# Adding the attention band mask in VectorE's row maximum instead of by mask matmuls

### Which function is being tuned?

```python
mask = (k_pos[:, None, :] >= 0) & (diff >= 0) & (diff <= WINDOW)      # WINDOW = 128

def attend_with_sinks(q, k, v, mask, sinks):
    s = jnp.einsum('...qkgd,...skd->...kgqs', q, k).astype(jnp.float32) * (HEAD_DIM ** -0.5)
    s = jnp.where(mask, s, -jnp.inf)
    sink = sinks.astype(jnp.float32).reshape(N_KV_HEADS, GROUP, 1, 1)
    m = jnp.maximum(s.max(-1, keepdims=True), sink)
    p = jnp.exp(s - m)
    denom = p.sum(-1, keepdims=True) + jnp.exp(sink - m)
    return jnp.einsum('...kgqs,...skd->...qkgd', (p / denom).astype(v.dtype), v)

q, k, v, glu = jnp.split(x @ w_in + b_in, ...)           # projection, D_MODEL 2048
attn = swa_prompt(q, k, v)                                # as above, blocks of 128
conv = silu(layer_norm(depthwise_conv31(glu)))            # 1024 channels
x = layer_norm(ALPHA * x + concat(attn, conv) @ w_out + b_out)
x = layer_norm(ALPHA * x + conv_ffn(x))                   # D_FF 5504
```

### What was edited?

The two mask matmuls ahead of each pair's scores go, and with them the bf16 identity and its load. VectorE's row maximum becomes an instruction that adds the mask to the scores, writes the sum to `probs` in SBUF and takes the maximum: one for each 256 columns, eight per head step in place of four over 512. One small memset is put ahead of each pair. ScalarE's exponential reads `probs` in place.

```diff
                 for pair in range(2):
-                    for kv in range(N_KV):
-                        pe.matmul(S(2 * kv + pair), ident_b[:, :], mask[:, pair, :], start=True, stop=False, skip_group_check=True)
                     for r in (2 * pair, 2 * pair + 1):
                         for kv in range(N_KV):
                             o, c = slice(kv * HEAD, (kv + 1) * HEAD), (r % 2) * 256
                             mm = pe.matmul(S(2 * kv + pair)[:, c:c + 256], q_s[o, N_META + P * r:N_META + P * (r + 1)],
-                                           kT[o, P * r:P * r + 256], start=False, stop=True, skip_group_check=True)
+                                           kT[o, P * r:P * r + 256], start=True, stop=True)
                     mm.then_inc(scores_ready, 1)
...
-                            act.activation(probs[:, b, i * 256:(i + 1) * 256], S(b)[:, i * 256:(i + 1) * 256], ACT.Exp,
+                            act.activation(probs[:, b, i * 256:(i + 1) * 256], probs[:, b, i * 256:(i + 1) * 256], ACT.Exp,
                                            bias=soft[:, 2, 2 * b + i:2 * b + i + 1], scale=SCALE,
                                            accum_out=soft[:, 3, 2 * b + i:2 * b + i + 1])
...
                 dve.wait_ge(scores_ready, j * 2 + (pair + 1))
+                dve.memset(soft[:, 1, 14:15], 0.0)
                 for b in (pair, 2 + pair):
-                    st.did(dve.tensor_reduce(soft[:, 0, 2 * b:2 * b + 2], S(b).rearrange("p (a b) -> p a b", a=2), AX.X, ALU.max))
+                    for i in range(2):
+                        c = slice(i * 256, (i + 1) * 256)
+                        st.did(dve.tensor_tensor_reduce(probs[:, b, c], S(b)[:, c], mask[:, pair, c], 1.0, NEG, ALU.add, ALU.max,
+                                                        soft[:, 0, 2 * b + i:2 * b + i + 1]))
```

More of the change, by code:

```diff
@@ L220, in build @@
         ident = keep("ident", [P, P])
-        ident_b = keep("ident_b", [P, P], BF16)
         ones = keep("ones", [P, 3, P])
@@ L760, in _ @@
             pe.wait_ge(consts_set, 9)
-            pe.wait_ge(par_loaded, 64)
+            pe.wait_ge(par_loaded, 48)
             for i in range(5):
@@ L1118, in _ @@
             act.dma_start(mask[:, :, :], dram["mask"]).then_inc(par_loaded, 16)
-            act.dma_start(ident_b[:, :], dram["ident_b"]).then_inc(par_loaded, 16)
             act.dma_start(ident[:, :], dram["ident"]).then_inc(par_loaded, 16)
@@ L1128, in _ @@
             act.dma_start(mask_m[:, :], dram["mask_m"]).then_inc(att_loaded, 16)
-            act.wait_ge(par_loaded, 64)
+            act.wait_ge(par_loaded, 48)
             prep(4, 0)
@@ L1769, in _ @@
                 prep(n, n % 2)
-            dve.wait_ge(par_loaded, 64)
+            dve.wait_ge(par_loaded, 48)
             dve.wait_ge(half_used, LOOP_A)
@@ L1796, in head_step @@
                 prep(n + 7, 1)
-            per = TAPS + 1 + 4 + 2 * 2 + 2 + 2 + 2
+            per = TAPS + 1 + 8 + 2 * 2 + 2 + 2 + 2
             head_step(0, LOOP_A, True, first=True)
@@ L2712, in layouts @@
     arrays["ident"] = np.eye(P, dtype=np.float32)
-    arrays["ident_b"] = np.eye(P, dtype=np.float32).astype(bf16)
     arrays["k_hist"] = state_attn_k[0].reshape(DEC_B, WINDOW, kv).transpose(2, 0, 1)
```

### Where does the old version spend its time?

One profiled execution on the slowest core, in us unless ns is written; L12 is line 12 of the kernel. 1 busy time (PEld: TensorE's weight loads), 2 busy tenths in 40 slices (PEclk: granted clock), 3 DMA queues, 4 the chain that ended last, 5 costly groups with the idle time before them and its releaser, 6 DMA issues. The chain is left out here.

```text
span 2088.9 us, 42540 instructions
## 1 busy us (share of the span) xinstructions
PE 2006.9 (96%) x15629; PEld 1976.6 (95%) x15637; DVE 1660.5 (79%) x2510; ACT 1021.0 (49%) x1528; POOL 439.6 (21%) x554
## 2 busy tenths in 40 slices
PE   8999999899995999999999999999999999999995
PEld 8999999799995999999999999999999999999994
DVE  3788888757579777777777777777877889898897
ACT  4344445423466555545555455554545545444544
POOL 0112222120450222221222222121211121112212
PEclk9999999899998999999999999999999999999997
DMA  6322222112566767676776767677776898779962
GB/s 221 108 79 76 75 75 75 46 51 81 173 199 197 181 180 186 179 189 182 185 192 173 195 176 188 182 181 189 180 189 186 218 244 214 202 203 228 219 177 99
DMA packets 123222, 343.40 MB, mean 164 GB/s; under 512 B 14516, under 2 KB 25012, under 8 KB 123120
## 3 DMA queue, kind: packets, MB, share of 16 engines
q1 hardware_dynamic: 94176, 259.88, 38.7%
q0 software_dynamic: 27792, 80.19, 22.3%
q10 hardware_dynamic: 1152, 1.96, 0.3%
HBM read 313.55 MB, written 23.97 MB: 162 GB/s over the span
## 5 line engine op out<-in xcount | busy, mean ns | idle before, releaser
L963 PE MATMUL acc<-comb,w_hi 128*128 128x274 f32 x4816 | 926.5, 291 | 26.4 <-DVE comb L2050 18.0
L963 PEld LDWEIGHTS acc<-comb,w_hi 128*128 128x128 f32 x4816 | 763.6, 190 | 28.7 <-issue 12.3
L963 PE MATMUL acc<-comb,w_lo 128*128 128x274 f32 x2408 | 697.0, 289 | 0.0
L963 PEld LDWEIGHTS acc<-comb,w_lo 128*128 128x128 f32 x2408 | 460.4, 191 | 0.0
L1073 PE MATMUL acc<-comb,w_hi 128*128 128x272 f32 x2240 | 424.4, 288 | 3.6 <-DVE w_lo L2188 3.0
L1073 PEld LDWEIGHTS acc<-comb,w_hi 128*128 128x128 f32 x2240 | 352.3, 189 | 5.9 <-DVE w_lo L2188 3.6
L1073 PE MATMUL acc<-comb,w_lo 128*128 128x272 f32 x1120 | 323.3, 289 | 0.0
L1352 ACT ACTIVATE w_hi<-sum 128x1024 fp32r<-128x1024 f32 x172 | 182.4, 1060 | 223.7 <-PE acc L963 119.1
L2000 DVE TENSOR_TENSOR w_lo<-sum,w_hi 128x1024 fp32r<-128x1024 f32 x172 | 210.6, 1224 | 91.3 <-ACT w_hi L1352 88.2
L2000 DVE TENSOR_TENSOR w_lo<-raw_a,w_hi 128x1024 fp32r<-128x1024 f32 x127 | 155.2, 1222 | 104.0 <-ACT w_hi L1352 103.8
L1073 PEld LDWEIGHTS acc<-comb,w_lo 128*128 128x128 f32 x1120 | 210.8, 188 | 0.0
(11 more groups left out here) (284 smaller groups left out, 3230.3 us busy)
## 6 DMA issues: line engine op xcount, KB each, us to landing
raw_a<-w_up SPq DMA_DIRECT2D x127, 512.0 KB, 6.1
stage<-w_stream SPq DMA_DIRECT2D x90, 512.0 KB, 3.6
sum<-w_up POOLq DMA_DIRECT2D x89, 512.0 KB, 7.2
sum<-w_up SPq DMA_DIRECT2D x88, 512.0 KB, 3.6
d_a<-w_down SPq DMA_DIRECT2D x96, 320.0 KB, 4.7
act_spill<-prod_f SPq DMA_DIRECT2D x43, 272.0 KB, 6.6
d_s<-w_down SPq DMA_DIRECT2D x32, 320.0 KB, 4.2
d_s<-w_down POOLq DMA_DIRECT2D x32, 320.0 KB, 7.2
```

The lines of the kernel that those rows point to most:

```text
L963: mm = pe.matmul(bank(BANK_OF[j]), wt[:, k * P:(k + 1) * P], prod_comb(j, k, b), start=start and q == 0, stop=stop and q == 2, skip_group_ ...
```

### How fast was the old version?

| | |
|---|---|
| time, median of 3 | 2089.78 us |
| the profiled execution | 2090.49 us, span 2088.9 us |
| TensorE matmul busy | 2006.9 us, 96% |
| VectorE busy | 1660.5 us, 79% |
| ScalarE busy | 1021.0 us, 49% |
| GpSimd busy | 439.6 us, 21% |
| 130 to 370 us: TensorE busy in each 40 us | 39.9 to 40.0 us |
| 130 to 370 us: VectorE busy in each 40 us | 34.4 to 35.4 us |
| 370 to 410 us: TensorE, VectorE busy | 30.05, 31.57 us |

### What happened to the run time?

New time over old: 0.9962, so close to no change.

| | before | after |
|---|---|---|
| time, median of 6 runs each | 2089.76 us (2087.01 to 2090.99) | 2081.47 us (2080.03 to 2082.73) |
| the profiled execution's span | 2088.9 us | 2081.2 us |
| a head step, from the third head's scores to the fourth's | 44.66 us | 43.47 us |

The ratio after to before is 0.9962, 95% interval 0.9952 to 0.9971: 8.3 us faster, within about 6 to 10. The forecast was 2084.3 us.

What follows compares the result with a forecast made beforehand. TensorE was taken to bound seven of eight attention heads, the softmax the eighth. The terms -7.6 + 1.1 = -6.5 us, less some 1 us of gain for small waits, gave 2084.3 us, range 2081.0 to 2092.0.

Steps and rivals of the forecast that it cites:

- What goes from TensorE: Attention stage: four mask matmuls per head removed, 0.54 us per pair, 1.08 per head, 7.6 in seven heads; eighth gains nothing.
- What VectorE gets: Row maxima: eight passes over 256 columns, about 3.5 us, replace 2.56; with memsets of about 0.1, some 1.1 more per head.
- a gate instruction of 0.44 us: VectorE's two-operand passes reading PSUM over 280 and 248 columns, 0.89 us together; eight such passes were to cost about 3.5.
- The way to the other side: Combined instruction costs 0.2 us more: VectorE's 2.7 per head overruns the room by 1.4, giving 2094.7 us; slower overall 0.15.
- The room of 2.4 us: Sixth half-column: low weights ready at 228.14, TensorE starts at 230.57; shorter TensorE and VectorE each take 1.1, just holding.
- Some 1 us for small waits: Taken off the forecast gain of 6.5 us, for small waits expected where the room is gone.
- The eighth head loses VectorE's excess in full: Eighth head: maxima lie on the path, TensorE waits 6.87 us for the probabilities, so VectorE's extra 1.1 us is lost.

### Why was the prediction right in its mechanism, and too small?

The main cause: in the first seven heads of the attention stage TensorE worked without a gap, and the mask matmuls were 1.19 us of its time per head. The head step fell from 44.66 to 43.47 us. With the mask matmuls left out and nothing else changed it was 43.47 as well, and the kernel took 2079.95 us (ratio 0.9954, interval 0.9937 to 0.9971). With them put back under VectorE's new form it was 44.66 and the kernel took 2089.8 us (ratio 1.0). Neither the exponential's reads from SBUF nor the new row maximum brings anything.

Point by point:

- **What goes from TensorE: 1.08 us per head, 7.6 in seven.** Too small: 1.19, so 8.3. The prediction timed from the first mask load to the first score; the other 0.11 lies at the borders of the blocks. The starts of the projection blocks on either side (9.50 us apart before, 8.31 after) hold all of it.
- **What VectorE gets: 1.1 us more per head.** This is the step that failed most. It was 0.34: the maxima of a pair take 1.49 us where they took 1.32. The pass was sized from a gate instruction of 0.44 us and the memsets added on top; passes of 256 columns follow one another at 0.34, and accumulator read and memset vanish in between. The way to the other side, an extra readout that costs 0.2 us each time, did not come: the readout is there, 0.08 us long, and hidden. The Trainium skill, "Vector Engine (DVE) Microarchitecture Reference", section "State that persists across instructions", names such a read as an instruction of its own (DVE_READ_ACCUMULATOR); the trace agrees that it is one, with DVE_READ_ACCUMULATOR2_ANT behind each pass, within the 0.34 us from one pass to the next.
- **The room of 2.4 us between VectorE's low weights and TensorE in the looped heads.** It was 2.0. The start of TensorE's sixth half-column was worked out, as 230.57 us, from the time at which VectorE took up its result; its first weights were loaded at 230.15, and the low weights were ready at 228.14. After the change 0.5 us were left (226.76 less 226.22). With 1.5 us of VectorE work added per head a head step grew by 0.98, which gives the same 0.5. The prediction would have left 0.2. That its room just held rests in part on luck: the room was taken 0.4 too large and VectorE's added work 0.8 too large.
- **Some 1 us for small waits.** Right in size by luck, as they were expected where the room is gone, and it is one wait, in the first head. The trace lists it with 0.76 us, and it cost 1.05: that head step went from 45.62 to 45.48 us only. So the room there was about 0.5 before (1.19 + 0.34 - 1.05). With the mask matmuls left out and nothing added the same wait was 0.39 us and cost 0.65.
- **The eighth head loses VectorE's excess in full.** Right in kind, 0.51 us instead of 1.1. VectorE's part is 0.34 to 0.36. The rest is ScalarE: from the start of the second pair's exponentials to the first normalisation are 2.07 us reading SBUF (396.11 to 398.18) and 1.91 reading PSUM (402.71 to 404.62), 0.04 for each of four. The Trainium skill, "VectorE: DVE Perf Modes", in the section on the TRN2 errata, gives ScalarE 52 cycles more for a source in SBUF than in PSUM, by its clock of 1.2 GHz an estimate of 0.043 us; the trace agrees.

The sum of what the traces show is -8.3 + 1.05 + 0.5 = -6.8; the first scores of all began 0.4 us later than before (80.09 against 79.69), which makes -6.4, and the trace has -6.45 at the eighth head's transposes. Another 1.2 us appeared between there and the end, mostly in the ConvFFN, whose code is the same. Its up projection, from its first weight load to the first of the down blocks, took 954.3 us before, 953.2 after, 953.8 with the mask matmuls left out and 956.0 with them put back, so it differs by up to 2.8 us between kernels whose code is the same there, and no effect of the change on it is shown. The median difference of 8.3 us has an interval of about 6 to 10 and doesn't tell 6.5 from 7.7.

Why the forecast gain was too small, 5.5 us against 8.3: 0.7 us too little was taken from TensorE and 0.6 too much charged in the eighth head. The other 1.5 us are within the scatter of the runs (2080.03 to 2082.73 after, 2087.01 to 2090.99 before). The measured 2081.47 lies close to the lower end of the range, 2081.0.

### What carries over to other kernels?

Where one engine has no gap, time the block to be removed between the starts of its neighbours on either side, and give the work to an engine only after measuring the room at the place where the full engine next waits for it. The average idle time of the engine that takes the work (here over 5 us of 45) is not that room: 0.5 us of it were left at the one step that mattered, and 1.5 us more per head cost 16.4 us in all. Take the cost of a wait from the distance between starts on either side of it: waits listed with 0.39 to 0.76 us cost 0.65 to 1.05. Price an added instruction by the distance between starts in a run of like ones, not by the length of its row.

### What did the hardware show that was not expected?

- A combined add and maximum over 256 columns of fp32 scores in PSUM and a bf16 mask in SBUF, written as fp32 to SBUF, comes every 0.34 us; a plain maximum over 512 took 0.64. Masking the scores was thus nearly free on VectorE.
- Past the room, cost grows faster than the work. With 3.0 us more of VectorE per head the kernel took 33.3 us more, 24 by the count of added work in eight heads. Behind seven waits of TensorE of 2.2 to 3.8 us the mean granted clock fell to 0.91 to 0.93 in a stretch of 20 us; behind the waits of 0.5 to 0.7 us with 1.5 us more of VectorE it stayed at 1.00. Behind one of 2.23 us the matmuls then began 0.47 us apart instead of 0.26 for seven rows, and the fall cost 1.5 us. It didn't fall behind every long one: behind waits of 1.99, 2.27 and 2.73 us it was 1.00 too.
- With 9 more VectorE instructions per head in the loop (a memset, four passes and four reads), VectorE stood still for 3.67 and 3.82 us at the two turns of the loop, and with 18 more for 2.15 and 2.30 us, with no wait that the profile shows. The Trainium skill, "Runtime: NRT & Kernel Launch", section on instruction fetch mechanics, says that a taken branch to code outside the two pages held forces a fetch before execution goes on. The gap stands where that would put it, and in none of the kernels with the shorter loop; that it is a fetch was not tested, and why the gap is shorter with more instructions stays open.
